# First norm of a two-layer trunk: scale half of adaLN first, shift as a bias of the query tiles

**Trace summary.** The page is one execution under the profiler, slowest core; times in us unless marked ns, Lnnn a source line. Parts: engine busy times, 40 slices in busy tenths (PEclk is TensorE's granted clock), DMA queues, the critical chain, the costliest instruction groups (busy, mean ns, idle before and its releaser), DMA issues.

```text
span 1115.4 us, 16350 instructions
## 1 busy us (share of the span) xinstructions
PE 1066.8 (96%) x6680; PEld 972.9 (87%) x6680; DVE 497.1 (45%) x953; ACT 412.2 (37%) x687; POOL 553.4 (50%) x422
## 2 busy tenths in 40 slices
PE   4799999997999999999999998899999999999997
PEld 3599899886998999999999897764899999999997
DVE  3657888238654222223333316287573232322122
ACT  0531322456324333333224244476443334333221
POOL 0364538541436555555666434203355665665662
PEclk9799999999999999999999999998999999999999
DMA  8633444456648666654656752412134444434441
GB/s 319 227 116 113 132 172 152 151 171 234 201 132 244 190 189 189 189 178 152 205 181 203 243 124 51 114 31 76 29 98 134 119 113 132 134 90 137 118 129 57
DMA packets 202054, 166.40 MB, mean 149 GB/s; under 512 B 20269, under 2 KB 184188, under 8 KB 201852
## 3 DMA queue, kind: packets, MB, share of 16 engines
q1 hardware_dynamic: 189568, 136.79, 41.1%
q10 hardware_dynamic: 12412, 28.58, 7.4%
HBM read 162.43 MB, written 2.92 MB: 148 GB/s over the span
## 4 chain that ended last, share of the span: by engine, by line
PE 80%; DVE 8%; ACT 3%; POOL 3%; DMA 3%; issue 1%; SPq 0%; ACTq 0%; DVEq 0%
PE banks L470 21%; PE banks L472 20%; PE banks L471 20%; PE banks L564 3%; POOL w_lo L1178 2%; PE banks L541 2%; PE banks L543 2%; PE banks L542 2%; PE banks L717 2%; ACT w_hi L1202 1%; PE banks L1022 1%; DVE xg_lo L1743 1%; PE banks L557 1%; PE banks L1038 1%; DMA xtok<-in_x_sample 1%
## 5 line engine op out<-in xcount | busy, mean ns | idle before, releaser
L1178 POOL TENSOR_TENSOR w_lo<-raw,w_hi 128x512 fp32r<-128x512 f32 (+2 forms) x397 | 526.7, 1357 | 544.6 <-ACT w_hi L1202 544.6
L1202 ACT ACTIVATE w_hi<-raw 128x2048 fp32r<-128x2048 f32 (+3 forms) x111 | 187.2, 1687 | 228.9 <-PE banks L472 138.7
L470 PE MATMUL banks<-xg_hi,w_hi 128*128 128x386 f32 x752 | 259.8, 345 | 1.0 <-POOL w_lo L1178 0.7
L472 PE MATMUL banks<-xg_hi,w_lo 128*128 128x386 f32 x752 | 255.0, 339 | 0.0
L471 PE MATMUL banks<-xg_lo,w_hi 128*128 128x386 f32 x752 | 254.5, 338 | 0.0
L470 PEld LDWEIGHTS banks<-xg_hi,w_hi 128*128 128x128 f32 x752 | 142.2, 189 | 10.8 <-issue 7.3
L470 PE MATMUL banks<-h_hi,w_hi 128*128 128x384 f32 (+1 forms) x424 | 146.5, 346 | 4.5 <-DVE h_lo L1715 3.2
L471 PE MATMUL banks<-h_lo,w_hi 128*128 128x384 f32 (+1 forms) x424 | 143.0, 337 | 0.0
L472 PE MATMUL banks<-h_hi,w_lo 128*128 128x384 f32 (+1 forms) x424 | 142.9, 337 | 0.0
L471 PEld LDWEIGHTS banks<-xg_lo,w_hi 128*128 128x128 f32 x752 | 142.0, 189 | 0.5
L472 PEld LDWEIGHTS banks<-xg_hi,w_lo 128*128 128x128 f32 x752 | 142.4, 189 | 0.0
(11 more groups left out here) (349 smaller groups left out, 1485.4 us busy)
## 6 DMA issues: line engine op xcount, KB each, us to landing
raw<-in_ffn_w SPq DMA_DIRECT2D x88, 512.0 KB, 5.1
raw<-in_ada_w SPq DMA_DIRECT2D x28, 1024.0 KB, 7.3
raw<-in_ffn_w SPq DMA_DIRECT2D x32, 704.0 KB, 4.6
vada_raw<-in_ada_w ACTq DMA_DIRECT2D x20, 1024.0 KB, 6.5
raw<-in_w_in_even SPq DMA_DIRECT2D x18, 1024.0 KB, 5.3
raw<-in_w_out_even SPq DMA_DIRECT2D x4, 1024.0 KB, 5.9
raw<-in_w_in_odd SPq DMA_DIRECT2D x3, 1024.0 KB, 5.4
raw<-in_w_in_odd SPq DMA_DIRECT2D x8, 256.0 KB, 4.6
```

The costliest lines, as they stand in the source:

```text
L470: pe.matmul(out, s_hi, m_hi, start=first and j == 0, stop=False)
L472: mm = pe.matmul(out, s_lo, m_hi, start=False, stop=last and j == len(terms) - 1)
L1178: ins = pool.tensor_tensor(low_part(s)[:, at:to], raw[u % RAW][:, at:to], high(s)[:, at:to].bitcast(F32), ALU.subtract)
L1202: act.activation(high(s)[:, 0:n], raw[u % RAW][:, 0:n], ACT.Copy)\
```

**Timings so far.**

- profiled execution, its own time: 1117.22 us
- its span: 1115.4 us
- TensorE matmul busy: 1066.8 us (96%)
- VectorE, ScalarE, GpSimd busy: 497.1, 412.2, 553.4 us
- 10 to 20 us: TensorE 7.21 us busy, loads 405 GB/s
- 20 to 30 us: TensorE 5.13 busy, granted clock 0.79, loads 341 GB/s
- 30 to 40 us: TensorE 6.92 busy, granted clock 0.67, loads 205 GB/s
- 40 to 50 us: TensorE 9.13 busy, granted clock 0.68, loads 266 GB/s
- 60 to 100 us: TensorE busy throughout, granted clock 1.00

**Task.**

```python
# x: (1, 128, 1024) context tokens and (1, 256, 1024) latent tokens; both pass through the same weights
sh1, sc1, g1, sh2, sc2, g2 = adaln(c, ada_w[l], ada_b[l])      # silu(c) @ ada_w + ada_b, split in six
h = rms_norm(x, norm1_g[l]) * (1.0 + sc1) + sh1
# layer 0
qa, fa_f, fa_b, ia, ga, qb, kb, vb, ob, gates = split_cols(h @ w_in, EVEN_SPLITS)   # h @ (1024 x 4624)
qa = heads(jax.nn.silu(qa), HA)
f = heads(lbd + (1.0 - lbd) * jax.nn.sigmoid(f_raw.astype(F32)), HA)                # for fa_f and fa_b
...  # gated recurrences, out projection, SwiGLU FFN; layer 1 with attention; final norm
```

**Patch.** The list of units now begins with adaLN 4, 5, 6 (scale), projection unit 0, adaLN 7 (scale), projection units 1 to 5. The tokens are loaded ahead of all of them. The four shift units are loaded into memory of their own, one ahead of projection unit 1 and three ahead of unit 2. Query tiles 0 to 3 are made from X times gain (high and low part), without the shift and the root; VectorE multiplies them by the root when it takes them out. TensorE multiplies the shift by the raw, unsplit weights of units 0 and 1, the result is turned into columns, and ScalarE adds it as the bias of the Silu of q. The full norm is made later, for tiles 4 and on. The raw buffers of units 0 and 1 are given back after the shift product, not after their split. Unit 2 has high and low parts of its own (x_hi, x_lo). The sums of squares come from ScalarE (Square over xtok, with accumulation), put on a diagonal and multiplied by ones in one matmul, where VectorE had squared and added X. In columns(), root(), features() and turn() the work is as before.

```diff
-SEAM_UNITS = (("up0", 0), ("in1", 3), ("uv", 1), ("up1", 0))
+SEAM_UNITS = (("in0", 2), ("up0", 0), ("in1", 3), ("uv", 1), ("up1", 0))
...
-    ada("start", 0, 6)
+    ada("start", 4, 7)
     add("in0", 1, DT, 256)
-    ada("start", 6)
+    ada("start", 7)
     add("in0", 5, DT, 256, 1)
...
-            modulation("start", 0, 2)
-            pe.wait_ge(S["x_in"], 32)
-            for c in range(NCH):
-                for g in range(2):
+
+            def start_scale(i):
+
+                u = number[("ada0", 4 + i)]
+                pe.wait_ge(raw_in[u % RAW], raw_need[u])
+                if i == 0:
+                    ada_out[0] = adas.fill(pe, ("ada", 1))
+                mm = strips(ada_out[0], i, raw[u % RAW][:, 0:2048].rearrange("p (k n) -> p k n", k=2))
+                if i < 3:
+                    mark(mm, ("ada", 4 + i))
+                    release[u] = (S["half_used"], marks[("ada", 4 + i)])
+                else:
+                    mm.then_inc(adas.done, 1)
+                    release[u] = (adas.done, adas.at[("ada", 1)] + 1)
+
+            def start_shift(i):
+
+                pe.wait_ge(S[f"shift_in{i}"], 16)
+                if i == 0:
+                    ada_out[0] = adas.fill(pe, ("ada", 0))
+                mm = strips(ada_out[0], i, shift_raw[i].rearrange("p (k n) -> p k n", k=2))
+                if i == 3:
+                    mm.then_inc(adas.done, 1)
+
+            def shift_rows(i):
+
+                u = number[("in0", i)]
+                w = raw[u % RAW][:, 0:2048].rearrange("p (k n) -> p k n", k=DT)
+                out = adas.fill(pe, ("in0_shift", i))
+                for k in range(DT):
+                    g = k % 4
+                    mm = pe.matmul(out[32 * g:32 * g + 32, 0:2 * P], shift[:, k, :], w[:, k, :], start=k < 4, stop=k >= 4,
+                                   skip_group_check=True)
+                mm.then_inc(adas.done, 1)
+                release[u] = (adas.done, adas.at[("in0_shift", i)] + 1)
...
+            pe.wait_ge(S["x_in"], 32)
+            turn_x(0, 3)
+            start_scale(0)
+            turn_x(3, 6)
+            start_scale(1)
...
-            modulation("start", 2, 6)
-            stat(0)
-            modulation("start", 6)
-            columns_to(2)
+            start_scale(2)
+            out = misc.fill(pe, ("stat", 0))
+            pe.wait_ge(S["diag_ready"], 1)
+            pe.matmul(out[:, 0:T], ones, diag[:].rearrange("p c t -> p (c t)"), start=True, stop=True).then_inc(misc.done, 1)
+            turn_x(6, 2 * NCH)
+            start_scale(3)
+            columns(("ada", 1), ("mod", 1), 1)
 
 
             in0 = lambda c: (number[("in0", c // 256)], c % 256)
-            first_features([("in0", 0), ("in0", 1)], number[("in0", 0)], 0)
-            for j in range(2, 12):
+            first_features([("in0", 0), ("in0", 1)], number[("in0", 0)], 0, x=(xg_hi, xg_lo), signal="xg0_ready")
+            for i in range(4):
+                start_shift(i)
+            features(("in0", 2), *in0(2 * P), x=(xg_hi, xg_lo))
+            columns(("ada", 0), ("mod", 0), 0)
+            features(("in0", 3), *in0(3 * P), x=(xg_hi, xg_lo))
+            columns_made[0] = 2
+            pe.wait_ge(S["shift_ready"], 1)
+            for i in range(2):
+                shift_rows(i)
+            first_features([("in0", 4), ("in0", 5)], number[("in0", 2)], 0)
+            for i in range(2):
+                columns(("in0_shift", i), ("in0_bias", i), i)
+            for j in range(6, 12):
...
+            sp.dma_start(xtok[:, 0, :], I["x_prompt"][0]).then_inc(S["x_in"], 16)
+            sp.dma_start(xtok[:, 1:3, :], I["x_sample"][0].rearrange("(c p) d -> p c d", p=P)).then_inc(S["x_in"], 16)
+            shifts_before = {number[("in0", 1)]: (0, 1), number[("in0", 2)]: (1, 4)}
             for u, (name, i, kt, cols) in enumerate(units):
-                if u == 2:
-                    sp.dma_start(xtok[:, 0, :], I["x_prompt"][0]).then_inc(S["x_in"], 16)
-                    sp.dma_start(xtok[:, 1:3, :], I["x_sample"][0].rearrange("(c p) d -> p c d", p=P))\
-                        .then_inc(S["x_in"], 16)
+                for n in range(*shifts_before.get(u, (0, 0))):
+                    sp.dma_start(shift_raw[n].rearrange("p (k n) -> p k n", k=2),
+                                 k_first(I["ada_w"][0])[:, 2 * n:2 * n + 2, 0:D]).then_inc(S[f"shift_in{n}"], 16)
                 if u >= RAW:
                     last = u - RAW
-                    if native[last]:
+                    if native[last] or units[last][:2] in (("in0", 0), ("in0", 1)):
...
+            def first_gained():
+                act.wait_ge(S["gain0"], 1)
+                for m in range(DT):
+                    for c, a, b in ((1, 0, TC), (0, TC, T)):
+                        ins = act.activation(xg_hi[:, m, a:b], X[:, m, a:b], ACT.Copy, scale=gain[:, 0, m, c:c + 1])
+                    ins.then_inc(S["xg0_hi"], 1)
+
             def first_norm():
-                root(0, rstd[:, 0, :])
                 for m in range(DT):
...
+            act.preload_act_table_set("natural_log_exp_and_others")
+            act.wait_ge(S["x_in"], 32)
             for c in range(NCH):
-                for g in range(2):
-                    dense.was_read(act, ("x", c, g))
-
-            split_to(1)
-            act.preload_act_table_set("natural_log_exp_and_others")
-            first_norm()
-            split_to(SPLIT)
+                e = act.activation(junk[:, :], xtok[:, c, :], ACT.Square, accum_out=sumsq[:, c:c + 1])
+                if c < NCH - 1:
+                    step(e)
+            e.then_inc(S["ss_ready"], 1)
+            root(0, rstd[:, 0, :])
             act.wait_ge(S["bounds_ready"], 1)
             act.activation(bound_exp[:, 0:2, :], bound_exp[:, 0:2, :], ACT.Exp).then_inc(S["bounds_exp"], 1)
+            split_to(1)
+            first_gained()
+            split_to(3)
+            first_norm()
 
 
             act.dma_start(const[:, 2 * P:NCONST], I["shape_constants"][:, 2 * P:NCONST]).then_inc(S["rest_in"], 16)
 
-            for j in range(12):
+            split_to(4)
+            act.wait_ge(S["q_bias_ready"], 2)
+            for h in range(H):
+                for c, a, b in ((1, 0, TC), (0, TC, T)):
+                    e = act.activation(q[:, h, a:b], q[:, h, a:b], ACT.Silu, bias=q_bias[:, h, c:c + 1])
+                e.then_inc(S["q_ready"], 1)
+            for j in range(4, 12):
                 ahead("in0", j // 2)
                 bk = dense.filled(act, ("in0", j))
-                h = j % 4
-                dst, f = ((q, ACT.Silu), (PF, ACT.Sigmoid), (SI, ACT.Sigmoid))[j // 4]
-                act.activation(dst[:, h, :], bk[:, 0:T], f).then_inc(dense.read(("in0", j)), 1)
+                dst = (PF, SI)[j // 4 - 1]
+                act.activation(dst[:, j % 4, :], bk[:, 0:T], ACT.Sigmoid).then_inc(dense.read(("in0", j)), 1)
...
+                    if m == 3:
+                        take_q(2)
                 low(DT - 1)
+
+            def take_q(j):
+
+                bk = dense.filled(dve, ("in0", j))
+                dve.tensor_tensor(q[:, j, :], bk[:, 0:T], rstd[:, 0, :], ALU.mult).then_inc(dense.read(("in0", j)), 1)
...
-            modulation("start", 0, 2)
-            for c in range(NCH):
-                for g in range(2):
+            step(dve.memset(shift[:, :, :], 0.0))
+
+            def take_x(first, end):
+                for n in range(first, end):
+                    c, g = n // 2, n % 2
                     bk = dense.filled(dve, ("x", c, g))
                     dve.tensor_copy(X[:, 4 * g:4 * g + 4, c * P:(c + 1) * P],
                                     bk[:, :].rearrange("p (j t) -> p j t", j=4)).then_inc(dense.read(("x", c, g)), 1)
+
+            take_x(0, 6)
+            dve.wait_ge(S["ss_ready"], 1)
+            for c in range(NCH):
+                ins = dve.tensor_scalar(diag[:, c, :], ident, sumsq[:, c:c + 1], None, ALU.mult)
+            ins.then_inc(S["diag_ready"], 1)
...
-            modulation("start", 2, 4)
-            dense.was_read(dve, ("x", NCH - 1, 1))
-            for m in range(DT):
-                add_squares(0, m)
-
-            modulation("start", 4)
-            biases_to(2)
-            gains(0)
-            first_norm()
-            dve.wait_ge(S["h_ready"], DT)
-            dve.memset(rs[:, T:TS], 1.0)
             b0, b1 = col("hgrn_lower_bounds")[:, 0:8], col("hgrn_lower_bounds")[:, 8:16]
             step(dve.tensor_tensor(bound_exp[:, 2, :], b0, b1, ALU.max))
             dve.tensor_tensor(bound_exp[:, 0, :], b0, bound_exp[:, 2, :], ALU.subtract)
             dve.tensor_tensor(bound_exp[:, 1, :], b1, bound_exp[:, 2, :], ALU.subtract).then_inc(S["bounds_ready"], 1)
+            take_x(6, 2 * NCH)
             dve.wait_ge(S["bounds_exp"], 1)
             step(dve.tensor_tensor(bound_exp[:, 2, :], bound_exp[:, 0, :], bound_exp[:, 1, :], ALU.add))
             step(dve.reciprocal(bound_exp[:, 2, :], bound_exp[:, 2, :]))
```

(91 more changed lines are left out.)

**Effect.** Change in run time: +1.0%.

The changed kernel took 1126.9 us (median of 4 runs, 1123.16 to 1128.17) against 1114.78 us (median of 4) for the kernel before on the same chip: ratio 1.0105, 95% interval 1.0085 to 1.0124. The profiled execution took 1128.17 us, its span is 1126.3 us, 10.9 us more than before.

A forecast was written before the change was run, and what follows sets the result against it. Loads bound the start, then TensorE: it starts near 29.5 us but idles 8 us for unit 2; six tiles finish at 77 against 69.8, plus 1 to 2 us for Silu: 8 us lost, 1123 us, range 1113 to 1130.

The forecast's parts named there:

- The gain at the start: Before the first projection matmul: four 1 MB shift units moved away save 10 us of load, so TensorE starts near 29.5.
- When the load of unit 2 is issued: After the shift product frees weight unit 0's raw buffer: near 53.5 us, followed by 5.3 us of load.
- When TensorE starts tiles 4 and 5: After unit 2's load (5.3 us), split (1.8) and first subtraction (about 1.5): at 62 us, with TensorE idle 8 us.
- VectorE's pace: Tiles 4 and 5, during the full norm: VectorE paces the pair at 1.45 us a step, eight steps, until 73.5 us.
- The split of the next unit behind the norm: After tiles 4 and 5: the next split follows the norm, 3.3 us, giving 77 us for six finished tiles against 69.8.
- The way to no loss: Load and split take 6 us after the product, six tiles done at 68, kernel 1114 us; within 0.5% given 0.22.
- The Silu pass over q in front of the evacuation of tiles 4 and 5: Behind tiles 4 and 5: the late Silu pass holds their banks for perhaps 1 to 2 us more.

**Why the prediction was right, and which terms were mis-sized.**

The prediction was a slower kernel, 1123 us in a range of 1113 to 1130, by 7 us that TensorE loses before the seventh of the twelve first tiles and 1 to 2 us behind it. Measured were 1126.9 us against 1114.78, slower by 12; in the profiled executions 10.0 us are lost before the seventh tile (it starts at 80.11 us against 70.14) and 1.8 between it and the value tiles.

**The main cause of the loss is that the raw buffer of the first projection unit is held until the shift product has read it, so that weight unit 2 is loaded only then, at 53.5 us, and TensorE stands idle for 14.5 us.** With a buffer of its own for unit 2, which changes nothing else but that unit 3 behind it is loaded earlier too, the idle time was gone and the kernel took 1108.17 us against 1113.72 for the kernel before; the ratio to the kernel before fell from 1.0105 to 0.9956, some 17 us. The 14.5 us of idling and the 2.3 us that the next two tiles lost at a lower clock add up to about as much. The rest of the change is a gain: with the own buffer it is faster than the kernel before.

- *The gain at the start: right.* Four 1 MB loads less in front of the first matmul were to bring it from 40.87 us to about 29.5. It started at 29.71.
- *When the load of unit 2 is issued: right.* Predicted 53.5 us, measured 53.49; it took 5.04 us where 5.3 were put in. To the hundredth this is luck: the shift product took 1.9 us and not 1, but its first half, which ends at 53.5, already frees the buffer.
- *When TensorE starts tiles 4 and 5: mis-sized.* The prediction let TensorE start once unit 2 was loaded, split and its first quarter subtracted: 62 us, 8 us of idling. Measured were 68.76 and 14.5 us. Two things were left out. The second of the two tiles needs the bank of tile 2, TensorE asks for both banks before the pair's first matmul, and VectorE takes tile 2 out only after the fourth ht and the third h_lo of the norm; the norm had made two ht by 50 us and could make no h_lo before ScalarE had split unit 2. And VectorE's next steps were slow: h_lo took 2.18 us and the ht behind it 2.69 (61.19 to 66.09), where such a step took 0.75 in the kernel before, while GpSimd made the low part of unit 2 from 60.54 to 65.81. The slow steps are 3.4 of the 6.8 us.
- *The clock: not in the sum.* After the idling the pair ran at a granted clock of 0.50 and then 0.78 and took 11.35 us (68.76 to 80.11); with the own buffer it took 9.04 us (54.25 to 63.29) at 1.00. The prediction had VectorE's pace (11.5 us) as the limit, which came to the same length for another reason: that this term fitted is luck. The pair ended 6.5 us later than the 73.5 predicted.
- *The split of the next unit behind the norm: too large.* 3.3 us of wait were put in; as the pair ended late, the split (ended at 76.3) was in its shadow and cost nothing. This error and that of the start partly cancel: the seventh tile started 3.1 us later than the 77 predicted, not 6.8.
- *The way to no loss: not taken.* It needed load and split of unit 2 to be through 6 us after the product. From the issue of the load to the first matmul it was 15.3 us, and 10.0 us with the norm made ahead of the split.
- *The Silu pass over q in front of the evacuation of tiles 4 and 5: right, 1 to 2 us predicted.* From the seventh tile to the value tiles it took 26.7 us (80.11 to 106.83), where it was 25.0 in the kernel before (70.14 to 95.10); 0.85 us of it TensorE waited for ScalarE to take out the first of the two tiles behind that pass.

The account up to the first value matmul, changed kernel less kernel before, from the two timelines: start -11.2; first pair until the next tile or shift unit -1.8 (10.23 against 11.99 us); four shift units behind it +3.6; tiles 2 and 3 with the columns between -0.1 (8.83 against 8.96); shift product +1.9; idle +14.5; tiles 4 and 5 +3.0 (11.35 against 8.32); the six tiles behind +1.8. The sum is +11.7 us, and the first value matmul moved from 95.10 to 106.83, by as much. The later stages give next to nothing back: the spans differ by 10.9, the medians by 12.1 us.

The bank was the wait that the trace named, with 14.5 us. Freeing it early, with the buffer still held, gave 1125.25 us, and making the norm before the split 1121.7 us; in both the rest of the wait only took another name. Freeing it on top of the own buffer gave nothing (1110.36 against 1108.17). The idle time before the pair was 14.5 us as changed, 9.6 with the bank freed early, 9.2 with the norm ahead of the split, and nothing with the own buffer. So the bank and the order of norm and split lengthen the idle time by some 5 us, but the load behind the shift product makes it.

In the changed kernel the granted clock falls within the 14.5 us without a matmul: it is 1.00 up to 56 us and 0.50, the lower level, from 58 to 74 us. The Trainium skill (TensorE: Matmul & The Clock Gate, Part 1) says that the throttled state is the default and that activity releases it; the trace agrees, with one matmul per 0.32 us until 74.5 us and one per 0.17 us after that.

**What to carry to other kernels.**

When a buffer of a ring gets a second, later reader, look up which load stands behind it in the ring, and put the time of that reader in the place of the old release. The whole path of that load (transfer, split, whatever the same engine does next in its order) then comes behind the new reader, and an idle TensorE pays again in clock (here 11.35 us for two tiles instead of 9.04). Take the releaser that a trace names as the last link only: undo the link that is farthest back, and see whether the wait goes or only changes its name.

**What was not expected of the hardware.**

VectorE and GpSimd seem to hold each other up. The timeline of the changed kernel, then that of the kernel with the bank of tile 2 freed first, then the changed kernel again:

```profile
60.54 5.27 POOL L1248 TENSOR_TENSOR x_lo<-raw,x_hi 128x512 fp32r<-128x512 f32 x4 [20.01 <-ACT x_hi L1272]
61.19 2.17 DVE L1803 SCALAR_TENSOR_TENSOR h_lo<-ht,mod,h_hi 128x128 fp32r<-128x128 f32 x2 [11.24 <-ACT h_hi L1309]
63.40 2.69 DVE L1811 SCALAR_TENSOR_TENSOR ht<-X,gain,rstd 128x128 f32<-128x128 f32 x2
...
66.78 0.75 DVE L1811 SCALAR_TENSOR_TENSOR ht<-X,gain,rstd 128x128 f32<-128x128 f32 x2
```

```profile
167.05 10.29 POOL L1248 TENSOR_TENSOR w_lo<-raw,w_hi 128x512 fp32r<-128x512 f32 x4 [8.35 <-ACT w_hi L1272]
...
172.66 0.94 DVE L2069 TENSOR_TENSOR Kd<-kf,SF 128x768 f32<-128x768 f32 x1
...
176.24 2.79 DVE L2069 TENSOR_TENSOR PFSI<-PFSI 128x768 f32<-128x768 f32 x2
...
177.39 0.45 PE L477 MATMUL banks<-h_hi,w_hi 128*128 128x384 f32 x1 [3.01 <-POOL w_lo L1248]
```

```profile
169.51 4.98 POOL L1248 TENSOR_TENSOR w_lo<-raw,w_hi 128x512 fp32r<-128x512 f32 x4 [7.45 <-ACT w_hi L1272]
```

In the first, two VectorE steps on tiles of two SBUF tensors take 2.17 and 2.69 us instead of 0.75 while GpSimd subtracts, and are quick again once it is done. The loads are not the cause: with the norm ahead of the split they move 380 and 354 GB/s from 56 to 60 us while the same steps run with GpSimd idle, and each takes 0.75 us. In the second timeline it is the other way round: the four subtractions take 10.29 us while VectorE runs a row of products without a gap from 170.92 us on, and TensorE waits 3.01 us for them; in the third, in which VectorE runs none of these products, they take 4.98 us. The Trainium skill (SBUF — State Buffer, SBUF: two separate sides) says that a VectorE instruction with two SBUF inputs and a GpSimd instruction that reads SBUF need the same port pair, which one of them holds for its whole instruction. The slow steps on both sides agree with that; that the port pair is the cause was argued from the coincidence in time, no run here took it apart. The wait of 3.0 us took back most of the 3.3 us by which the value tiles began earlier with the bank freed first: 0.8 us were left when the next output weights were issued (215.18 us against 215.94).
